# The ones-matmuls of two latent norms, split into six chunks in two other banks and spread between units

### Which function is being tuned?

```
u = x @ w_in                       # c_q (384), c_kv (256), k_r (32), attention gate ag (512), ...
q   = rms_norm(c_q, q_norm_g) @ w_uq
lat = rms_norm(c_kv, kv_norm_g)    # rms_norm: x * rsqrt(mean(x*x) + eps) * g
k_rope = rope(k_r)
...
b_attn = (o * silu(ag)) @ attn_up
```

### What does the change do?

The six matmuls with ones go one by one (`squares(n)`, n = 0 to 5; 0 to 2 are q's chunks, 3 to 5 kv's) into banks 6 and 7 in turn. Two stand between units 4 and 5, two between unit 5 and gate 0, two between gates 0 and 1. From the third on, each waits until ACT has read its bank (`rt_ready` of two before). The waits of the second norm for `unit_free[1]` and of gates 0 and 1 for `rt_ready` go; one for the sixth `rt_ready` comes before the latent rows are turned. ACT takes six square roots of 344 columns in place of two of 1032, all still ahead of its `CNH` copies. DVE waits for the third and the sixth of them.

```diff
+                def squares(n):
+                    par, c = divmod(n, 3)
+                    pe.wait_ge(sq_sum, 2 * l + par + 1)
+                    if n >= 2:
+                        pe.wait_ge(rt_ready, 6 * l + n - 1)
+                    nc.tensor.matmul(PS[:, 6 + n % 2, 0:CH], ONES[:], SQ[:, (KQ - 1, KQ + KC - 1)[par], c * CH:(c + 1) * CH],
+                                     start=True, stop=True).then_inc(ss_done, 1)
                 for s in range(B_G):
                     unit(l, s, rows(XH), rows(XL))
-                for par, k in ((0, KQ - 1), (1, KQ + KC - 1)):
-                    pe.wait_ge(unit_free[par], q_of(l, 4 + par) + 2)
-                    pe.wait_ge(sq_sum, 2 * l + par + 1)
-                    for c in range(3):
-                        last = nc.tensor.matmul(PS[:, 3 * par + c, 0:CH], ONES[:], SQ[:, k, c * CH:(c + 1) * CH],
-                                                start=True, stop=True)
-                    last.then_inc(ss_done, 1)
+                    if s >= 4:
+                        squares(2 * (s - 4))
+                        squares(2 * (s - 4) + 1)
                 for m in range(PAIRS):
-                    if m < 2:
-                        pe.wait_ge(rt_ready, 2 * l + m + 1)
                     unit(l, B_G + m, rows(XH), rows(XL))
+                    if m == 0:
+                        squares(4)
+                        squares(5)
...
+                pe.wait_ge(rt_ready, 6 * l + 6)
...
-                for par, width in ((0, Q_LORA), (1, KV_LORA)):
-                    act.wait_ge(ss_done, 2 * l + par + 1)
-                    nc.scalar.activation(thirds(RT[:, par, :]), bank_set(par), ACT.Sqrt, bias=EPSC[:],
-                                         scale=1.0 / width).then_inc(rt_ready, 1)
+                for n in range(6):
+                    par, c = divmod(n, 3)
+                    act.wait_ge(ss_done, 6 * l + n + 1)
+                    nc.scalar.activation(RT[:, par, c * CH:(c + 1) * CH], PS[:, 6 + n % 2, 0:CH], ACT.Sqrt, bias=EPSC[:],
+                                         scale=1.0 / (Q_LORA, KV_LORA)[par]).then_inc(rt_ready, 1)
...
-                    dve.wait_ge(rt_ready, 2 * l + par + 1)
+                    dve.wait_ge(rt_ready, 6 * l + 3 * par + 3)
```

### Where does the old version spend its time?

The page is one execution under the profiler, slowest core; times in us unless marked ns, Lnnn a source line. Parts: engine busy times, 40 slices in busy tenths (PEclk is TensorE's granted clock), DMA queues, the critical chain, the costliest instruction groups (busy, mean ns, idle before and its releaser), DMA issues.

```text
span 2289.5 us, 34503 instructions
## 1 busy us (share of the span) xinstructions
PE 2097.4 (92%) x12982; PEld 1912.9 (84%) x12982; DVE 883.2 (39%) x1464; ACT 400.7 (18%) x637; POOL 626.7 (27%) x633
## 2 busy tenths in 40 slices
PE   2998888899999999999869988889999999999995
PEld 1997787726999999999869977884289999999994
DVE  7065666523530110421352666663245111033216
ACT  3122333211010000200121233331111000020002
POOL 5332110001343333433252211110024333333334
PEclk9999999999999999999979999999999999999997
DMA  3211000461121111112011100024411211111111
GB/s 122 67 40 40 10 16 6 140 234 39 49 66 47 48 47 41 44 48 60 19 48 47 44 20 9 18 64 153 169 46 48 70 46 46 46 40 50 53 46 74
DMA packets 71071, 132.85 MB, mean 58 GB/s; under 512 B 10232, under 2 KB 20744, under 8 KB 70574
## 3 DMA queue, kind: packets, MB, share of 16 engines
q1 hardware_dynamic: 65924, 127.04, 17.8%
q10 hardware_dynamic: 5052, 4.59, 0.6%
HBM read 124.90 MB, written 7.16 MB: 58 GB/s over the span
## 4 chain that ended last, share of the span: by engine, by line
PE 81%; DVE 9%; issue 6%; ACT 2%; POOL 1%; DVEq 0%; DMA 0%; ACTq 0%; POOLq 0%; SPq 0%
PE PS L431 60%; PE PS L483 4%; PE PS L450 3%; PE PS L496 3%; PE PS L526 2%; PE PS L461 2%; DVE MX L1018 2%; PE PS L499 1%; DVE RT L971 1%; PE PS L594 1%; PE PS L551 1%; POOL QL L395 1%; DVE CR L973 1%; DVE STAT L896 1%; PE PS L467 1%
## 5 line engine op out<-in xcount | busy, mean ns | idle before, releaser
L371 POOL CAST WH<-RAW 128x512 fp32r<-128x512 f32 (+3 forms) x296 | 182.5, 617 | 1196.9 <-issue 661.6
L431 PE MATMUL PS<-XH,WH 128*128 128x344 f32 x2016 | 432.4, 323 | 10.3 <-DVEq L1133 5.5
L431 PE MATMUL PS<-XL,WH 128*128 128x344 f32 x2016 | 430.5, 322 | 0.0
L431 PE MATMUL PS<-XH,WL 128*128 128x344 f32 x2016 | 427.4, 320 | 0.0
L373 POOL TENSOR_TENSOR WL<-RAW,WH 128x512 fp32r<-128x512 f32 (+3 forms) x296 | 357.7, 1209 | 23.7
L431 PEld LDWEIGHTS PS<-XH,WH 128*128 128x128 f32 x2016 | 339.9, 189 | 13.4 <-DVEq L1133 7.2
L431 PEld LDWEIGHTS PS<-XL,WH 128*128 128x128 f32 x2016 | 343.4, 190 | 0.0
L431 PEld LDWEIGHTS PS<-XH,WL 128*128 128x128 f32 x2016 | 337.9, 189 | 0.0
L483 PEld LDWEIGHTS PS<-V,PTS 128*128 128x128 f32 x1152 | 145.3, 194 | 3.7
L483 PE MATMUL PS<-V,PTS 128*128 x1152 | 145.1, 273 | 0.0
L807 ACT ACTIVATE PB<-PS,NB 128x128 f32<-128x128 f32 (+7 forms) x128 | 94.7, 740 | 215.1 <-DVE NB L1019 199.1
(11 more groups left out here) (200 smaller groups left out, 2883.9 us busy)
## 6 DMA issues: line engine op xcount, KB each, us to landing
RAW<-in_wstream SPq DMA_DIRECT2D x232, 256.0 KB, 2.6
PGR<-in_pages SPq DMA_DIRECT2D x96, 320.0 KB, 4.7
PGA<-in_pages SPq DMA_DIRECT2D x32, 320.0 KB, 4.7
out_y_all<-HT SPq DMA_DIRECT2D x8, 512.0 KB
RAW<-in_wstream SPq DMA_DIRECT2D x24, 128.0 KB, 2.0
RAW<-in_wstream SPq DMA_DIRECT2D x16, 192.0 KB, 2.3
PLR<-in_ple ACTq DMA_DIRECT2D x2, 1032.0 KB, 4.8
HT<-in_x_all SPq DMA_DIRECT2D x2, 1024.0 KB, 7.4
```

The source lines that it names most:

```text
L371: pool.tensor_copy(WH[:, slot, 0:size], RAW[:, slot, 0:size]).then_inc(w_high[slot], 1)
L431: last = nc.tensor.matmul(PS[:, 3 * par + c, 0:CH], w[:, slot, at], x(k)[:, c * CH:(c + 1) * CH], start=(k == 0 and n == 0), stop=(k == kt ...
```

### How long did it take before?

| | before |
|---|---|
| median of 3 runs | 2291.58 us (2291.19 to 2294.05) |
| span of the profiled execution, first to last instruction | 2289.5 us |
| its own time beside the span | not listed; the runs shown lie 1.7 to 4.6 us above the span |
| mean granted TensorE clock | 0.969 of full |
| PE busy | 2097.4 us (92%) |
| DVE / ACT / POOL busy | 883.2 / 400.7 / 626.7 us |
| L563, the matmuls with ones | 24 records, median 452 ns |
| L971, the reciprocals | 4, 26.4 us together |

### What did the forecast say?

Bound by DVE's way from unit 5's end to its product of gate 1; 1.16 + 1.45 - 1.13 + 0.36 + 0.89 = 2.73 us a layer, +5.5 for two, gives 2297.0 us, range 2292.3 to 2301.0.

### Faster or slower?

The kernel needs nearly the same time, 0.28% more.

The changed kernel takes 2299.3 us (median of 12 runs, 2297.45 to 2302.97), the kernel before, run beside it, 2293.36 (2290.95 to 2295.69): ratio 1.0028, 95% interval 1.0021 to 1.0036, so 4.8 to 8.3 us slower. The profiled execution has a span of 2297.5 us, where the first one of before had 2289.5.

What follows compares the result with a forecast made beforehand.

Steps and rivals of the forecast that it cites:

- What bounds the stretch: From unit 5's end to gate 3: DVE's way to its product of gate 1 sets the time, not PE.
- the sign named for a wrong reading: At gate 3: if it started without a wait, the prediction's reading of the chain would be wrong.
- The pair ahead of unit 5, +1.16: Two ones-matmuls ahead of unit 5 end it, and DVE's rope part, 1.16 us later in each layer.
- Gate 0 earlier, the casts with it: Gate 0 begins 2.39 us earlier; POOL's casts move from 138.15 to 135.76 and from 149.53 to 148.30.
- A: Rope part: an earlier POOL cast and subtraction hold up DVE's two last casts, +1.45 us a layer; lower bound 0.
- The open point: Rope part: whether POOL holds up DVE instructions on 32 partitions; 1.45 us if so, else 0; rival without collision, chance 0.20.
- B: First scalings: POOL's subtraction that held up the first one now runs under the reciprocal, -1.13 us a layer.
- C: First scalings: POOL's cast meets the second scaling nearly evenly; +0.36 us if the scaling is ahead, +1.45 if the cast is.
- E: Second scalings, after gate 1: POOL's cast and subtraction hold them up, +0.89 us a layer; bounds -0.36 and 1.45 - 0.36.
- The clock's rival: PE's clock falls in the new gaps; at gate 3 that adds 1.97 us a layer, giving 2301.0 us; chance 0.10.
- PEclk under 1.00 behind 155: Granted PE clock below full level after 155 us in the profile; would show the case of a falling clock.
- The rival that has the cast first everywhere: At the first scalings POOL's cast wins: 1.09 us more a layer, 7.6 in all, 2299.2 us; chance 0.26.

Runs made afterwards that it cites:

- e1: Changed kernel with the two chunks ahead of unit 5 moved behind it, so four stand between unit 5 and gate 0; 2292.77 us, ratio 1.0000.
- e4: Changed kernel with q's chunks behind units 3 and 4, its reciprocal and scalings ahead of the rope part; 2289.99 us, ratio 0.9991; run again 2288.62, 0.9983.
- e2: Changed kernel with one more GpSimd wait: gate 2's weight split begins only when VectorE is through with the rope part; 2295.42 us, ratio 1.0011.
- e3: Changed kernel with three idle ones-matmuls (1.7 us, result unused) between gates 1 and 2, where TensorE stood; 2303.86 us, ratio 1.0051.
- e5: Changed kernel with two more GpSimd waits: gate 2's split after the rope part, the values' weights' split after the last scaling; 2293.11 us, ratio 1.0001.

### Why was the prediction right, and where its steps were not?

- **What bounds the stretch**: right. DVE's way sets gate 2, and all but 0.1 us of gate 3's delay. That gate 3 starts without a wait, the sign named for a wrong reading, came from the lower clock in gate 2. The removed waits gained nothing while DVE was late (after, e1); in e4, where DVE is no longer late, PE runs through without a wait.
- **The pair ahead of unit 5, +1.16**: right, it takes 1.16 in the chain.
- **Gate 0 earlier, the casts with it**: ACT's copy of unit 4 stands 1.08 later in this profile (117.38 for 116.30), and so much is to be taken off: the cast forecast at 135.76 came at 136.86 - 1.08 = 135.78, that of 148.30 at 149.38 - 1.08 = 148.30.
- **A, +1.45**: (1.52 - 1.23) + (2.32 - 1.22) = 1.39. The open point, whether instructions on 32 partitions are held up too, is settled: they are. The Trainium skill, SBUF — State Buffer, section Who interferes with whom, makes no exception for them; the 2.32 against 1.22 agrees.
- **B, -1.13**: right; the first scaling takes 1.29 in place of 2.41.
- **C, +0.36 or +1.45, nearly even**: 4.06 - 3.70 = 0.36 in three layers of the changed kernel and 5.18 - 3.70 = 1.48 in three. The forecast and its rival are one kernel; each layer of each execution takes one or the other.
- **E, +0.89**: the step that failed. It took gate 2 to run at full clock, with the cast 6.10 us behind its start. The clock fell there, the cast came 164.59 - 156.96 = 7.63 behind it, when the first of the two scalings (163.45) was running, and they took 2.85 as before. In place of 0.89 stands the 0.1 by which PE at the lower clock was later than DVE. e2 and e3 show E where the clock holds: 3.56 and 3.57, so 0.7.
- **The clock's rival** was right that the clock falls behind one of the new gaps, and wrong about the place: ahead of gate 2, where most of it is hidden, in place of gate 3, where only e3 had it. There the fall took 1.5 us, for 1.97 in the rival's sum. So its sign, PEclk under 1.00 behind 155, came without its 2301.0.

The forecast was 2297.0 us, 5.5 more than before; measured are 2299.3, 5.9 more than the 2293.36 of before beside it, and inside the range. The sum a layer was 2.73; measured in the stretch it is 1.9 or 3.1, on the mean of six layers 64.7 - 62.2 = 2.5, 5.0 for two against 5.5 forecast. That it comes so near is in part luck: E was 0.8 too high, and C, taken at 0.36 throughout, came at 1.48 in half of the layers, 0.56 more on the mean. The rival that has the cast first everywhere, 2299.2, meets 2299.3 by the number alone: it counts E in full. The times say 4.8 to 8.3. The first two profiles are 8.0 apart: 3.8 in the two stretches, 1.1 ahead of the first, the rest between and behind them. These other parts vary without any change: from gate 3 of the first layer to unit 4 of the second 1060.39 and 1061.03 us in the two profiles of before, 1062.40, 1061.59 and 1061.34 after. All that lies outside the two stretches takes 2165.1 and 2164.9 us in the profiles of before, 2169.3, 2167.5 and 2167.4 after, and 2164.4 to 2166.2 in e1, e2, e3 and e5, which have the changed kernel's code there. So nothing shows that the change makes that part longer, but why the three profiles after are the longest stays open.

### What carries over to other kernels?

A wait that one engine spends in one place may be the slack of another engine's longer way; see which engine releases the next wait behind it before removing the first. When an order of matmuls is changed, follow what hangs on their releases too: here a GpSimd split that came 2.4 us earlier cost more (1.39 us a layer) than the matmuls that were moved (1.16), and two waits put on GpSimd took the loss away again. Taking waits off an engine that is not late gained nothing here; moving work off the way of the late one, as q's norm in e4, gained 1.9 us a layer.

### What did the runs show of the hardware that was not expected?

- Which of two instructions gets through can hang on 0.01 us as the profile lists it: GpSimd, listed 0.03 us behind VectorE's start, went first (149.27 against 149.24), and listed 0.04 us behind it was held up (149.38 against 149.34). What hangs on it is 1.1 us (5.18 against 4.06).
- In all six layers of the changed kernel a gap between units at full work, of 2.07 us in three and 3.20 in three, was followed by a fall of the granted clock (0.81 over 9 us in the first; in there 0.50 from 159 to 161, the level of 1.2 GHz). A gap of 1.84 us ahead of gate 3 in e2 and one of 1.85 in the first layer of e3 left it at 1.00, while 1.85 us in the second layer of e3, behind another gap of 1.46, was followed by a fall (0.57 over 4 us). The Trainium skill, TensorE: Matmul & The Clock Gate, section What's actually happening, has the clock fall after idleness; that much agrees.
- Filling a gap with idle matmuls kept the clock up where they stood and made the kernel slower (1.0051 in place of 1.0028). In the first layer of e3 the reason is seen: the low clock had kept GpSimd's next split behind the start of VectorE's second scalings (2.85), and at full clock it met them (3.57). In the second layer the clock fell ahead of gate 3 instead, where nothing hides the 1.5 us that it took.
